# An encoder block on eight cores: zeros multiplied while the first tokens load, roots' rows later, fewer matmuls for memory's squares, gates as three products

## What was changed

At the start GpSimd clears a tile, and TensorE multiplies it three times (512, 512 and 256 columns) into an unused bank. `root_rows(0)` goes from before tile 1 to before tile 3 of its unit, `root_spread(0)` from before tile 4 to before tile 5. ScalarE squares the memory one chunk earlier, VectorE adds the eight squared tiles in three steps, and TensorE sums over the partitions with one matmul in place of eight; the squares have a place of their own, so that the copy `mem_h` is also one chunk earlier. The gates `z` are made from `XH`, `XL` and a split `own_w`, as three products, with the root as a scale of the Silu. In the tail of attention, one product is taken before `largest(0)` and its addition later; the split of ("gu", 1), whose low part GpSimd makes, goes ahead of `h_high(2)`; at the end, the second half of the result is scaled by ScalarE and stored by ScalarE's queue, and the two sums of squares are joined in one step.

```diff
-    (mem_sq, mem_h), _ = run(W0 + 16384, ("mem_sq", [P, KT, M], F32), ("mem_h", [P, KT, M], F32R))
+    (mem_h,), _ = run(W0 + 24576, ("mem_h", [P, KT, M], F32R))
+    (mem_sq,), _ = run(small_end, ("mem_sq", [P, KT, M], F32))
+    (own_l,), _ = run(G0, ("own_l", [P, KT * HALF], F32R))
+    (own_h,), end = run(small_end, ("own_h", [P, KT * HALF], F32R))
...
# sync
-            for n in range(2):
-                sp.wait_ge(res_done, n + 1)
-                sp.dma_start(out[:, n * HALF:(n + 1) * HALF], res[:, n * HALF:(n + 1) * HALF]).then_inc(s_out, 16)
+            sp.wait_ge(res_done, 2)
+            sp.dma_start(out[:, 0:HALF], res[:, 0:HALF]).then_inc(s_out, 16)
...
# scalar
             split_weights(10)
+            act.wait_ge(s_own, 48)
+            for part in range(2):
+                w = slice(part * PIECE, (part + 1) * PIECE)
+                nc.scalar.activation(own_h[:, w], own_w[:, w], ACT.Copy).then_inc(wdt_hi, 1)
             split_weights(11)
             act.wait_ge(z_proj, 1)
-            nc.scalar.activation(zn[:], PS[:, 5], ACT.Silu).then_inc(z_done, 1)
+            nc.scalar.activation(zn[:], PS[:, 5], ACT.Silu, scale=rn[:, 2, 0:1]).then_inc(z_done, 1)
...
-                    if q == 6:
+                    if q == 5:
                         act.wait_ge(mem_scaled, 1)
+                        act.wait_ge(v_proj, TC)
                         nc.scalar.activation(mem_h[:], memX[:], ACT.Copy).then_inc(mem_hi, 1)
...
+                if q == 3:
+                    act.wait_ge(s_mem, 16)
+                    nc.scalar.activation(mem_sq[:], memX[:], ACT.Square).then_inc(msq_done, 1)
                 if q == 4:
-                    act.wait_ge(s_mem, 16)
-                    act.wait_ge(v_proj, TC)
-                    nc.scalar.activation(mem_sq[:], memX[:], ACT.Square).then_inc(msq_done, 1)
-                if q == 5:
                     act.wait_ge(rs_inv, 3)
...
             split("gu", 0)
             split("gu", 2)
+            split("gu", 1)
             h_high(2)
-            split("gu", 1)
             split("gu", 3)
...
             norm_root(3)
+            act.wait_ge(res_done, 1)
+            act.wait_ge(nroot_done, 5)
+            nc.scalar.activation(res[:, HALF:D], res[:, HALF:D], ACT.Copy, scale=rt[:, 2, 2:3]).then_inc(nroot_done, 1)
+            act.wait_ge(nroot_done, 6)
+            act.dma_start(out[:, HALF:D], res[:, HALF:D]).then_inc(s_out, 16)
...
# gpsimd
+            nc.gpsimd.memset(x_sum["b11"][:, 0], 0.0).then_inc(swap_zero, 1)
...
# tensor
-                    if u == 2 and k == 1:
+                    if u == 2 and k == 3:
                         root_rows(0)
-                    if u == 2 and k == 4:
+                    if u == 2 and k == 5:
                         root_spread(0)
...
+            pe.wait_ge(swap_zero, 1)
+            zero = x_sum["b11"][:, 0]
+            for n in (HALF, HALF, M):
+                mm(PS[:, 6, 0:n], zero[:, 0:P], zero[:, 0:n], start=True, stop=True)
             first_chunk()
...
+            def own_gates():
+                for k in range(KT):
+                    if k % 4 == 0:
+                        pe.wait_ge(wdt_lo, 2 + k // 4)
+                    w = slice(k * HALF, (k + 1) * HALF)
+                    mm(PS[:, 5], XH[:, k, 0:P], own_h[:, w], start=k == 0, stop=False)
+                    mm(PS[:, 5], XL[:, k, 0:P], own_h[:, w], start=False, stop=False)
+                    last = mm(PS[:, 5], XH[:, k, 0:P], own_l[:, w], start=False, stop=k == KT - 1)
+                last.then_inc(z_proj, 1)
...
-            own_proj(3, 5, z_proj)
+            own_gates()
...
-                if q == 5:
-                    pe.wait_ge(msq_done, 1)
-                    for k in range(KT):
-                        last = mm(PS[:, 1, 0:M], ones, mem_sq[:, k], start=k == 0, stop=k == KT - 1)
-                    last.then_inc(msum_done, 1)
+                if q == 4:
+                    pe.wait_ge(sq_added, KT - 1 + 16 + 1)
+                    mm(PS[:, 1, 0:M], ones, mem_sq[:, 0], start=True, stop=True).then_inc(msum_done, 1)
...
# vector
             split_weights(10)
+            for part in range(2):
+                w = slice(part * PIECE, (part + 1) * PIECE)
+                dve.wait_ge(wdt_hi, 2 + part)
+                tt(own_l[:, w], own_w[:, w], own_h[:, w].bitcast(F32), ALU.subtract).then_inc(wdt_lo, 1)
             turn_k(1)
...
+                if q == 3:
+                    dve.wait_ge(msq_done, 1)
+                    own.done(tt(mem_sq[:, 0:4], mem_sq[:, 0:4], mem_sq[:, 4:8], ALU.add))
+                    own.done(tt(mem_sq[:, 0:2], mem_sq[:, 0:2], mem_sq[:, 2:4], ALU.add))
+                    tt(mem_sq[:, 0], mem_sq[:, 0], mem_sq[:, 1], ALU.add).then_inc(sq_added, 1)
+                    own.mark(tt(memX[:], memX[:], par[:, G_MEM:G_MEM + KT].unsqueeze(2).to_broadcast([P, KT, M]), ALU.mult))
                 if q == 4:
-                    dve.wait_ge(msq_done, 1)
-                    own.mark(tt(memX[:], memX[:], par[:, G_MEM:G_MEM + KT].unsqueeze(2).to_broadcast([P, KT, M]), ALU.mult))
-                if q == 5:
                     dve.wait_ge(msum_done, 1)
...
             low_part("mk", 0)
+            own.done(take_share(TC - 1))
             largest(0)
-            add_share(TC - 1)
...
             dve.wait_ge(nroot_done, 5)
-            for n in range(2):
-                ts(res[:, cols(n)], res[:, cols(n)], rt[:, 2, 2:3], None, ALU.mult).then_inc(res_done, 1)
+            ts(res[:, cols(0)], res[:, cols(0)], rt[:, 2, 2:3], None, ALU.mult).then_inc(res_done, 1)
```

More of the change, by code:

```diff
@@ L194, in build @@
     (w_side, e_side), _ = run(C0 + 6 * TC * 16 * 4, ("w_side", [P, TC, NH], F32), ("e_side", [P, TC, NH], F32))
-    (ef, lam, lam_t, a_stat, a_nm, a_sum, a_inv, o_stat, y_stat, rt, m_max, m_sum), top = run(
-        top, ("ef", [P, 16], F32), ("lam", [P, 8], F32), ("lam_t", [P, 2, HD], F32), ("a_stat", [P, 8], F32), ("a_nm", [P, 8], F32), ("a_sum", [P, 8], F32),
+    (lam_t,), _ = run(C0 + 4 * TC * 16 * 4, ("lam_t", [P, 2, HD], F32))
+    (ef, lam, a_stat, a_nm, a_sum, a_inv, o_stat, y_stat, rt, m_max, m_sum), top = run(
+        top, ("ef", [P, 16], F32), ("lam", [P, 8], F32), ("a_stat", [P, 8], F32), ("a_nm", [P, 8], F32), ("a_sum", [P, 8], F32),
         ("a_inv", [P, 2, 8], F32), ("o_stat", [P, 4, 4], F32), ("y_stat", [P, 4, 2], F32), ("rt", [P, 3, 4], F32), ("m_max", [P, 2, 4], F32),
@@ L199, in build @@
     assert top <= G0, top - G0
+    small_end = top
     (w_dtp,), _ = run(C0 + 4 * TC * 16 * 4, ("w_dtp", [P, KT, 32], F32R))
@@ L241, in build @@
     (own_w,), _ = run(G0, ("own_w", [P, KT * HALF], F32))
+    (own_l,), _ = run(G0, ("own_l", [P, KT * HALF], F32R))
+    (own_h,), end = run(small_end, ("own_h", [P, KT * HALF], F32R))
+    assert end <= G0
     slot_at = {"A": W0 + 16384, "B": W0, "C": XL0, "D": XL0 + 16384, "E": XH0, "F": XH0 + 16384, "G": G0}
@@ L506, in _ @@
                 if h == 0:
-                    sp.wait_ge(swap_zero, 1)
+                    sp.wait_ge(swap_zero, 2)
                 if h >= 2:
@@ L1197, in proj, with own_queries @@
                 last.then_inc(blk_done, 1)
-            def own_proj(n, bank, signal):
-                pe.wait_ge(s_own, 16 * n)
+            def own_queries():
+                pe.wait_ge(s_own, 32)
                 for k in range(KT):
-                    last = mm(PS[:, bank], hown[:, k, 2:2 + P], own_w[:, k * HALF:(k + 1) * HALF], start=k == 0, stop=k == KT - 1)
-                last.then_inc(signal, 1)
+                    last = mm(PS[:, 4], hown[:, k, 2:2 + P], own_w[:, k * HALF:(k + 1) * HALF], start=k == 0, stop=k == KT - 1)
+                last.then_inc(q_proj, 1)
+            def own_gates():
[7 more added lines that the diff above has]
+                last.then_inc(z_proj, 1)
             proj(0)
@@ L1237, in _ @@
             pe.wait_ge(xn_done, 1)
-            own_proj(2, 4, q_proj)
+            own_queries()
             proj(6)
@@ L2053, in _, with take_share, add_share @@
             own.mark(tt(y_n[:], xs_n[:], par[:, DSKIP:DSKIP + 8].unsqueeze(2).to_broadcast([P, NH, HD]), ALU.mult))
-            def add_share(q):
+            def take_share(q):
                 dve.wait_ge(yo_done, q)
                 into = y_o if q == 1 else y_t
-                own.done(tt(into[:], PS[:, 5 + q % 2].rearrange("p (h d) -> p h d", d=HD), e_side[:, q].unsqueeze(2).to_broadcast([P, NH, HD]), ALU.mult))
+                return tt(into[:], PS[:, 5 + q % 2].rearrange("p (h d) -> p h d", d=HD), e_side[:, q].unsqueeze(2).to_broadcast([P, NH, HD]), ALU.mult)
+            def add_share(q):
+                own.done(take_share(q))
                 if q > 1:
@@ L2122, in _ @@
             dve.wait_ge(y_read, 1)
+            own.done(tt(y_o[:], y_o[:], y_t[:], ALU.add))
             own.done(tt(y_n[:], y_n[:], y_o[:], ALU.add))
@@ L2283, in _ @@
                 dve.wait_ge(xo_done, n + 5)
```

(16 more changed lines are left out.)

## What the kernel has to compute

```python
h = rms_norm(x, ffn1_norm_g)                                  # x is 1024 x 1024, float32
x = x + 0.5 * swiglu(h, ffn1_w_gate, ffn1_w_up, ffn1_w_down)  # d_ff 2816
h = rms_norm(x, mix_norm_g)
proj = h @ w_in                                               # z, xs, B, C, dt, q, k, v
y_ssd = ssd_mixer(...)        # convolution, states, gate silu(z), grouped norm
y_diff = diff_attention(...)  # 4 heads, rotary, head norm
x = x + concat(y_ssd, y_diff) @ w_out
m = rms_norm(mem, mem_norm_g)                                 # mem is 256 x 1024
x = x + memory_cross_attention(rms_norm(x, xattn_norm_g), m, w_q, w_kv, w_o)
x = x + 0.5 * swiglu(rms_norm(x, ffn2_norm_g), ffn2_w_gate, ffn2_w_up, ffn2_w_down)
return rms_norm(x, final_norm_g)
```

## Baseline

| | |
|---|---|
| time, median of 2 runs | 1095.33 us (1094.54 to 1096.12) |
| the profiled execution's own time | 1095.15 us |
| its span on the slowest core (core 4) | 1093.4 us |
| spans of the eight cores | 1090.6 to 1093.4 us |
| TensorE (PE) busy | 1070.1 us, 98% |
| VectorE (DVE), ScalarE (ACT), GpSimd (POOL) busy | 748.4, 468.8, 55.3 us |
| chain that ended last, by engine | PE 88%, DVE 4%, DMA 3%, ACT 2% |
| longest waits of TensorE | 8.2 us in 3 for the first `XH`, 1.8 `xl`, 1.6 `u`, 1.3 `sl`, 1.3 `ssum`, 1.1 `att`, 1.0 `low_F` |
| DMA, 1000 to 1060 us | busy share 1.00, 341 GB/s; TensorE busy 60.0 of 60 us |

### Its profile

The page is one execution under the profiler, slowest core; times in us unless marked ns, Lnnn a source line. Parts: engine busy times, 40 slices in busy tenths (PEclk is TensorE's granted clock), DMA queues, the critical chain, the costliest instruction groups (busy, mean ns, idle before and its releaser), DMA issues.

```text
span 1093.4 us, 12959 instructions; the slowest of 8 cores (1090.6 to 1093.4 us)
## 1 busy us (share of the span) xinstructions
PE 1070.1 (98%) x5092; PEld 880.0 (80%) x5092; DVE 748.4 (68%) x938; ACT 468.8 (43%) x617; POOL 55.3 (5%) x42
## 2 busy tenths in 40 slices
PE   7999899999999999999999999999999999999997
PEld 5788688888888888878888888787879979887886
DVE  5669967777686656546765663588764586878986
ACT  6312633333333333424543552114213365668774
POOL 0000000000000000000200112200100100032000
PEclk9899999999999999999999999999999999999999
DMA  8231365866765243489778773233311153999991
GB/s 255 73 99 47 114 172 168 271 200 184 229 216 191 76 144 107 135 229 266 192 195 196 192 184 99 77 109 95 96 49 40 40 193 116 300 344 334 344 341 67
DMA packets 60317, 185.23 MB, mean 169 GB/s; under 512 B 5216, under 2 KB 5728, under 8 KB 49888
## 3 DMA queue, kind: packets, MB, share of 16 engines
q1 hardware_dynamic: 59680, 183.34, 55.3%
q10 hardware_dynamic: 576, 1.05, 0.4%
HBM read 151.60 MB, written 32.24 MB: 168 GB/s over the span
## 4 chain that ended last, share of the span: by engine, by line
PE 88%; DVE 4%; DMA 3%; ACT 2%; POOL 1%; issue 1%; SPq 0%; POOLq 0%; DVEq 0%; ACTq 0%
PE PS L1153 10%; PE PS L1155 10%; PE PS L1154 10%; PE PS L1125 6%; PE PS L1126 5%; PE PS L1127 5%; PE PS L1374 5%; PE PS L1376 4%; PE PS L1375 4%; PE PS L1183 3%; PE PS L1185 3%; PE PS L1184 3%; PE PS L1067 2%; PE PS L1068 2%; PE PS L1069 2%; PE PS L1278 1%
## 5 line engine op out<-in xcount | busy, mean ns | idle before, releaser
L1154 PE MATMUL PS<-xl,op_h 128*128 128x512 f32 x504 | 196.0, 389 | 0.0
L1671 DVE TENSOR_TENSOR sl<-sr,sh 128x1024 fp32r<-128x1024 f32 x77 | 94.8, 1235 | 70.4 <-ACT sh L623 69.7
L623 ACT ACTIVATE sh<-sr 128x1024 fp32r<-128x1024 f32 x77 | 81.4, 1060 | 104.8 <-DMA sr<-hid_ops 104.5
L1125 PE MATMUL PS<-sh 128*128 128x512 f32 x308 | 119.9, 389 | 1.3 <-DVE sl L1671 1.3
L1126 PE MATMUL PS<-sl,sh 128*128 128x512 f32 x308 | 119.8, 389 | 0.0
L1127 PE MATMUL PS<-sh,sl 128*128 128x512 f32 x308 | 119.8, 389 | 0.0
L1153 PE MATMUL PS<-XH,op_h 128*128 128x512 f32 x288 | 113.3, 394 | 3.0 <-DVE u L1684 1.6
L1154 PEld LDWEIGHTS PS<-xl,op_h 128*128 128x128 f32 x504 | 94.6, 188 | 20.6
L1676 DVE TENSOR_TENSOR wgu_rest<-wgu_raw,op_h 128x512 fp32r<-128x512 f32 x72 | 49.7, 691 | 66.1 <-ACT op_h L641 66.1
L660 ACT ACTIVATE u<-u 128x512 f32<-128x512 f32 x36 | 22.7, 632 | 128.0 <-DVE u L1684 128.0
L656 ACT ACTIVATE u<-PS 128x512 f32<-128x512 f32 x54 | 32.2, 597 | 89.8 <-PE PS L1155 89.8
(11 more groups left out here) (479 smaller groups left out, 2409.3 us busy)
## 6 DMA issues: line engine op xcount, KB each, us to landing
wgu_raw<-in_wgu SPq DMA_DIRECT2D x21, 1024.0 KB, 5.7
sr<-hid_ops SPq DMA_DIRECT2D x77, 256.0 KB, 4.5
hid_ops<-hs SPq DMA_DIRECT2D x10, 1792.0 KB, 8.3
raw_G<-in_w_tail SPq DMA_DIRECT2D x12, 1024.0 KB, 15.1
down_x<-in_wd SPq DMA_DIRECT2D x22, 512.0 KB, 9.4
wd_sums<-down_x SPq DMA_DIRECT2D x11, 1024.0 KB, 9.5
sr<-wd_sums SPq DMA_DIRECT2D x44, 256.0 KB, 3.5
raw_A<-in_w_tail SPq DMA_DIRECT2D x9, 1024.0 KB, 15.2
```

Of the source, the lines that this page charges most:

```text
L623: nc.scalar.activation(step_high[n % 7][:], step_raw[n % 7][:], ACT.Copy).then_inc(gu_hi, 1)
L1125: mm(o, h[:, 0, w], h[:, 1], start=t == 0 and not on, stop=False, skip_group_check=on)
L1154: mm(o, h[:, k], x_ops_l[j][:, k], start=False, stop=False, skip_group_check=on)
L1671: tt(step_rest[n % 7][:], step_raw[n % 7][:], step_high[n % 7][:].bitcast(F32), ALU.subtract).then_inc(gu_lo, 1)
```

## Forecast, written ahead of the run

TensorE, busy 98% of the span, was taken as the bound. Gains of 4.4 (roots), 1.3 (gates), 3.0 (squares), 1.0 (split) and 0.6 (end) sum to 10.3 us: 1095.3 to 1085.0 us, range 1082.0 to 1089.5.

## Measured

Change in run time: -0.43%.

The changed kernel takes 1089.68 us (median of 43 runs) against 1095.54 us (42 runs) for the kernel before; the ratio is 0.9957, with a 95% interval of 0.9938 to 0.9976. That interval is wide because five of the 37 executions compared took 1103 to 1104.5 us; the median of the other 32 is 1089.3 us (for the kernel before 1095.3 us), later differences are told against that, and of the kernels with the gates and the squares put back, and of the runs beside them, such executions (and two cores of one profile) are left out in the same way. The profiled execution spans 1085.0 to 1087.1 us on the eight cores, before it was 1090.6 to 1093.4 us.

The account below looks back on a forecast made before the run.

Parts of the forecast that it names:

- the earlier split for GpSimd: In attention's tail, splitting ("gu", 1) earlier removes TensorE's wait of 1.04 us; 1.0 us gained in the sum.
- the roots' rows: Rows two tiles later: squares' sum is ready, TensorE's 1.34 us idle goes, clock expected to hold; about 4.4 us gained.
- the squares: Memory's squares: 16 TensorE passes (3.4 us) become 2 (0.4 us), VectorE's three additions fall into idle time; 3.0 us gained.
- the end: Kernel's end, shared by two engines and two queues: some 0.6 us gained, an estimate.
- The forecast's own terms: Last full-speed matmul (about 33.7) to 43.05: 9.3 us, holding 12 tile matmuls (2.8 us full-speed) and rows (1.8 to 2.75).
- Gates: Gates' 16 passes (6.9 us) become 24 products (5.5 us), extra split in VectorE's and ScalarE's idle time; 1.3 us gained.
- Zeros: Multiplying zeros at the start gives nothing by itself, since TensorE waits there for tokens from the DMA anyway.

## Review

### Why the prediction was wrong

The change was forecast to take the kernel from 1095.3 to 1085.0 us, 10.3 us faster, in a range of 1082.0 to 1089.5 us. It came out at 1089.7 us, 5.9 us faster. The direction was right; the sum was 4.4 us too large, and the time lies 0.2 us above the range. The step that failed is the earlier split for GpSimd: forecast to gain 1.0 us, it lost 0.9 us, 1.9 of the 4.4 us. Most of the rest is two terms of the right kind and the wrong size, the roots' rows (4.4 us forecast, 3.0 to 3.4 us measured) and the squares (3.0 us forecast, 2.4 us measured), and the end (0.6 us forecast, 0.1 us measured).

The main cause of what was measured is the later place of the roots' rows, the 16 matmuls of one column that add up the tokens' squares, two tiles later in their unit. Moved alone in the kernel before, they took it from 1095.4 to 1092.1 us; put back alone in the changed kernel, they took it from 1089.3 to 1092.3 us. With the rows two tiles earlier TensorE idles 1.1 to 2.2 us for the squares' sum and runs the rows in 1.9 to 3.2 us; the granted clock falls to 0.50 (1.2 GHz) for some 3 to 7 us. At the later place it doesn't idle ahead of them, the rows take 1.84 us and the clock stays at 1.00. The Trainium skill, "TensorE: Matmul & The Clock Gate" (Part 1, What's actually happening), has the half clock as the default state, which activity lifts and idleness brings back; this trace agrees: ahead of every fall in the kernels before and after TensorE had idled, 1.1 to 2.2 us with the rows behind them, or 1.9 to 3.3 us while the tokens load. Second comes the single matmul for the memory's squares: with eight put back the chunk loop is 2.5 us longer. Third come the gates as three products: put back they cost 1.3 us of the path.

Step by step:

- Roots, forecast 4.4 us: the wait for the squares' sum and the half clock went as forecast, but a term was left out. The later place lets TensorE run two tiles more, and if the first chunk ended early it now waits up to 1.31 us for `wgu_l`, the low part of the weights of its next tiles, which VectorE makes only after 5.2 us of work on the squares' sum. From the end of the first chunk to the first Strassen product (L1172) a core that ended the chunk at 32.1 us took 75.5 us before and 72.3 us after, 3.1 us gained. Cores that ended it at 34.1 us or later don't wait and took 70.7 to 70.8 us, 4.7 us less than 75.5; so the new wait is worth 1.6 us, and a late chunk is in part made up for. The forecast's own terms, 9.3 us less 2.8 less 1.8 to 2.75, give 3.8 to 4.7 us, and 4.4 was taken of them. On the median core the stretch gained 4.0 us in the profiled run of the changed kernel, where the chunk ended 1.0 us later, and 3.3 to 3.5 us in kernels where it didn't. Measured in the whole time: 3.0 to 3.4 us.
- Gates, forecast 1.3 us: right, 7.60 to 6.30 us.
- Squares, forecast 3.0 us: the matmuls gave it (3.62 to 0.59 us), but the loop got only 2.4 us shorter. VectorE's three additions were to fall into its idle time; they pushed its work on the root of the memory's norm back by 0.6 us, ScalarE's copy `V` came behind that root, and a unit of the values' matmuls now waits 0.33 us for it, which takes 0.56 us out of the path. Without the additions that wait is gone.
- Earlier split for GpSimd, forecast to take TensorE's wait of 1.04 us away for nothing: this step failed outright; it lost 0.9 us. The wait for GpSimd did go, but waits of 0.88 us for `hT_l` and 0.81 us for the residual came in its place, and each wait costs some 0.24 us beyond its idle time, since matmuls overlap. ScalarE's copy of the normed input was pushed back 0.7 us, and VectorE's subtractions took 1.37 and 3.37 us beside GpSimd's in place of 0.69 and 2.28. With that one line put back the stretch was 28.4 us again in place of 29.3, and the kernel took 1088.5 us. The Trainium skill, "GPSIMD Engine Reference" (1. Specifications), says that GpSimd's SBUF interfaces are shared with VectorE, with contention for instructions that read two SBUF inputs; this trace agrees: both are such subtractions, while VectorE's addition that reads PSUM took 0.68 us beside GpSimd's work.
- The end, forecast 0.6 us as an estimate: 0.1 us. ScalarE's half of the result takes 0.72 us, and its store is issued at 1084.31 us, 0.30 us after SyncE's; with both stores on SyncE's queue the second was issued 0.4 us after the first, so little is won there. The other part, one step less for the sum of squares, was not tried alone.
- Zeros, forecast nothing: right as to gain. With them fewer of the first chunk's matmuls run at half clock, but TensorE waits for tokens anyway, and on five of eight cores the clock fell in the gaps of the load. Without them the kernel took 1088.5 us; whether the 0.8 us are theirs or scatter stays open.
- Not forecast: TensorE's wait for `att` fell from 1.1 to 0.4 us, and 0.2 us came back in the next stretch. The likely cause, not tried alone, is the addition of the last share of the states, moved behind the first maximum of attention.

By stretches of the median core: 4.0 less 1.0 (roots and first chunk), 1.3 (gates), 2.4 (squares), 0.45 (`att`) and 0.1 us (end) gained, 0.9 us lost (split), and 0.6 us lost ahead of the projections, where every run differs; in all 5.75 us, and the spans' medians differ by 5.7 us (1092.2 to 1086.5).

### What to carry to other kernels

A wait of TensorE that is followed by sparse work can cost more than the wait (here 1.1 to 2.2 us of idle time ahead of 16 one-column matmuls cost 3.0 to 3.4 us in all): read the granted clock behind it, and move the sparse work to where its input is ready. Then ask what the engine meets next once that wait is gone; here it was the low part of the weights, 1.3 us. When a wait is taken away by moving another engine's work forward, look at who shares an engine or a memory interface with it there, since the wait may come back larger under another name. Multiplying zeros ahead of work that is waiting for DMA gained nothing here, since the gaps remained.

### What the runs showed of the hardware

The granted clock's column reads 1.00 until the first change that the trace holds, whatever the clock was. In the kernel before, core 3, the timeline of TensorE shows

```profile
8.04 1.19 PE L1088 MATMUL PS<-XH,wgu_h 128*128 128x512 f32 x2 [8.04 <-ACT XH L608]
9.04 1.05 PE L1094 MATMUL PS<-XH,wgu_l 128*128 128x512 f32 x2
...
12.81 0.70 PE L1088 MATMUL PS<-XH,wgu_h 128*128 128x512 f32 x2
13.35 0.62 PE L1094 MATMUL PS<-XH,wgu_l 128*128 128x512 f32 x2
```

The pairs at 9 to 10 us take 1.05 us, as at a granted 0.50, while the windows there say 1.00. So the kernel before ran at half clock in the load as well, on all eight cores up to 7.8 to 14.5 us, and the zeros of the changed one moved the stretch on this core to 13 to 17 us (granted 0.50 in the window 14 to 16) rather than removing it. Counting low clocks by the column alone makes the zeros look worse than they are: its mean was 0.997 or less on 84 of 256 core records of the changed kernel and on 0 of 32 without zeros, but of the load's matmuls 46 (all eight cores of the profiled run) took over 0.55 us with the zeros, where 0.39 is full clock, and 90 without them. In time the zeros gained nothing measurable all the same.
